# Two gate rows change heads in the order of a hybrid decoder block on eight cores

## The diff under test

Heads 2 and 4 now have a gate row between their second and third key steps, beside the two rows that every head of the first six has. So 11 rows, not 13, are left for heads 6 and 7: head 6 has one between its scores, four behind them, and none any more between T(6) and S(7,0); head 7 has one between its scores and five, not six, behind them. The point at which VectorE combines a head's maps stays at the same place behind the scores, and so do the openings of two memory cells; their row names shift. The first feature tile of the tokens, ("x", 0), stands in the stream of transfers behind gate(3,4), where it stood behind gate(3,2).

```diff
     for h in range(6):
         plan += [("S", h, 0), gate[0], ("S", h, 1)]
-        plan += [("K", h + 2, q) for q in range(4)] + [("T", h), gate[1]]
-        gate = gate[2:]
-    plan += [("S", 6, 0), gate[0], ("S", 6, 1)] + gate[1:5] + [("T", 6), gate[5]]
-    gate = gate[6:]
-    plan += [("S", 7, 0), gate[0], ("S", 7, 1)] + gate[1:7] + [("T", 7)]
+        keys = [("K", h + 2, q) for q in range(4)]
+        rows = 3 if h in (2,4) else 2
+        if rows == 3:
+            keys.insert(2, gate[1])
+        plan += keys + [("T", h), gate[rows - 1]]
+        gate = gate[rows:]
+    plan += [("S", 6, 0), gate[0], ("S", 6, 1)] + gate[1:5] + [("T", 6)]
+    gate = gate[5:]
+    plan += [("S", 7, 0), gate[0], ("S", 7, 1)] + gate[1:] + [("T", 7)]
...
-TOKENS_AFTER = {("gate", 3, 2): (0,), ("gate", 3, 7): (1,), **{("retV", d, 1): (d + 2,) for d in range(KT - 2)}}
+TOKENS_AFTER = {("gate", 3, 4): (0,), ("gate", 3, 7): (1,), **{("retV", d, 1): (d + 2,) for d in range(KT - 2)}}
...
     if kind == "gate":
-        return (200, 2550) if s[1:] in ((2, 5), (3, 4)) else None
+        return (200, 2550) if s[1:] in ((2, 7), (3, 5)) else None
...
-        cells += [(w_at + 4 * PITCH, ("gate", 2, 2), ("retU", 0), "kf", DA_HEADS),
-                  (hi_at, ("gate", 2, 3), ("retU", 1), "k_lo", DA_HEADS),
+        cells += [(w_at + 4 * PITCH, ("gate", 2, 4), ("retU", 0), "kf", DA_HEADS),
+                  (hi_at, ("gate", 2, 5), ("retU", 1), "k_lo", DA_HEADS),
...
-                elif kind == "gate" and n in ([2, 5], [3, 4]):
+                elif kind == "gate" and n in ([2, 7], [3, 5]):
                     combine(4 + n[0])
```

More of the change, by code:

```diff
@@ L1658, in _ @@
                     run(step)
-                elif step[0] == "K" and step[2] == 0 or step[0] == "gate" and step[1:] in ((2, 5), (3, 4)):
+                elif step[0] == "K" and step[2] == 0 or step[0] == "gate" and step[1:] in ((2, 7), (3, 5)):
                     run(step)
```

## What the kernel has to compute

```python
u = rmsnorm(h, norm_mix_g)
qa, ka, va, qr, kr, vr, gr_out, g_a, g_r = jnp.split(u @ w_in, SPLIT_POINTS, axis=-1)
y_da = diff_attention(qa, ka, va, lam, lam_init, head_g)      # 8 heads of 2 maps, causal, ALiBi
y_ret = head_rms(retention(qr, kr, vr)) * silu(gr_out)        # 4 heads
merged = sigmoid(g_a) * (y_da @ w_proj_da) + sigmoid(g_r) * (y_ret @ w_proj_ret)
h = h + merged @ w_out
h = h + square(relu(rmsnorm(h, norm_mlp_g) @ w_up)) @ w_down
out = rmsnorm(h, final_norm_g)                                # 1024 tokens + 16 meta tokens, width 1024
```

## Baseline

| what | value |
|---|---|
| median of 3 runs | 569.66 us (567.24 to 570.38) |
| profiled execution's own time | 569.48 us |
| its span, slowest core (core 2) | 567.6 us; the cores 556.1 to 567.6 us |
| mean granted TensorE clock | 0.980 on core 2, 0.988 to 0.998 on the others |
| busy on core 2 | TensorE 536.6 us (95%), VectorE 382.6 us (67%), ScalarE 319.5 us (56%) |
| DMA | 110.71 MB, mean 195 GB/s |

### Profiler output for the unedited kernel

One profiled execution on the slowest core, in us unless ns is written; L12 is line 12 of the kernel. 1 busy time (PEld: TensorE's weight loads), 2 busy tenths in 40 slices (PEclk: granted clock), 3 DMA queues, 4 the chain that ended last, 5 costly groups with the idle time before them and its releaser, 6 DMA issues.

```text
span 567.6 us, 7096 instructions; the slowest of 8 cores (556.1 to 567.6 us)
## 1 busy us (share of the span) xinstructions
PE 536.6 (95%) x2716; PEld 448.6 (79%) x2716; DVE 382.6 (67%) x508; ACT 319.5 (56%) x416; POOL 0.2 (0%) x4
## 2 busy tenths in 40 slices
PE   2999899999999999999899999999999899999995
PEld 1978576997897798777588888888888677888884
DVE  3897572283576777668767966524426779998985
ACT  4876363443336454555778655354326667867772
POOL 0000000000000000000000000000000000000000
PEclk9999899999999999996999999999999989999999
DMA  8999829014102312369646465474329999999981
GB/s 235 330 337 333 268 61 299 10 39 148 37 1 76 111 30 83 111 180 321 195 130 241 148 191 207 159 237 171 113 75 278 327 329 335 324 342 335 323 296 38
DMA packets 30530, 110.71 MB, mean 195 GB/s; under 512 B 3520, under 2 KB 3904, under 8 KB 30368
## 3 DMA queue, kind: packets, MB, share of 16 engines
q1 hardware_dynamic: 30352, 110.05, 59.9%
q10 hardware_dynamic: 144, 0.20, 0.1%
HBM read 109.71 MB, written 0.52 MB: 194 GB/s over the span
## 4 chain that ended last, share of the span: by engine, by line
PE 81%; DMA 6%; DVE 6%; ACT 4%; issue 2%; SPq 0%; DVEq 0%; ACTq 0%
PE psum L682 22%; PE psum L683 22%; PE psum L684 21%; DMA w_raw<-in_w 4%; PE psum L814 3%; PE psum L813 3%; PE psum L916 3%; PE psum L722 2%; DMA xt_raw<-in_xt 2%; PE psum L706 2%; PE psum L820 1%; DVE w_lo L670 1%; DVE xt_raw L1345 1%; PE psum L838 1%; ACT xt_hi L1053 1%
## 5 line engine op out<-in xcount | busy, mean ns | idle before, releaser
L670 DVE TENSOR_TENSOR w_lo<-w_raw,w_hi 128x1024 fp32r<-128x1024 f32 x170 | 199.2, 1219 | 46.3 <-ACT w_hi L1053 45.8
L1053 ACT ACTIVATE w_hi<-w_raw 128x1024 fp32r<-128x1024 f32 x170 | 174.6, 1057 | 78.5 <-DMA w_raw<-in_w 49.4
L682 PE MATMUL psum<-xt_hi,w_hi 128*128 128x348 f32 x192 | 63.4, 330 | 11.4 <-DVE xt_lo L1334 11.4
L683 PE MATMUL psum<-xt_lo,w_hi 128*128 128x348 f32 x192 | 62.5, 326 | 0.0
L684 PE MATMUL psum<-xt_hi,w_lo 128*128 128x348 f32 x192 | 62.4, 325 | 0.0
L682 PEld LDWEIGHTS psum<-xt_hi,w_hi 128*128 128x128 f32 x192 | 36.8, 192 | 12.8 <-issue 12.1
L682 PE MATMUL psum<-w_hi,xo_hi 128*128 128x512 f32 x84 | 36.8, 438 | 4.5 <-DVE w_lo L670 4.5
L1118 ACT ACTIVATE z<-z,few 128x1044 f32<-128x1044 f32 x16 | 18.7, 1167 | 35.2 <-DVE few L1413 31.6
L683 PEld LDWEIGHTS psum<-xt_lo,w_hi 128*128 128x128 f32 x192 | 36.7, 191 | 0.0
L684 PEld LDWEIGHTS psum<-xt_hi,w_lo 128*128 128x128 f32 x192 | 36.7, 191 | 0.0
L1408 DVE CUSTOM_DVE_ANT_0 z<-psum,bias 128x1044 f32<-128x1044 f32 x16 | 19.9, 1246 | 24.2 <-PE psum L814 24.1
(11 more groups left out here) (214 smaller groups left out, 1090.7 us busy)
## 6 DMA issues: line engine op xcount, KB each, us to landing
w_raw<-in_w SPq DMA_DIRECT2D x184, 512.0 KB, 13.9
xt_raw<-in_xt SPq DMA_DIRECT2D x8, 522.0 KB, 11.5
x_raw<-in_w SPq DMA_DIRECT2D x8, 512.0 KB, 6.3
decay<-in_decay SPq DMA_DIRECT2D x1, 1504.0 KB, 11.2
bias<-in_dist SPq DMA_DIRECT2D x1, 522.0 KB, 4.0
xo_raw<-in_xo SPq DMA_DIRECT2D x1, 512.0 KB, 16.7
xq<-in_x_own SPq DMA_DIRECT2D x1, 512.0 KB, 17.4
x_res<-in_x_own SPq DMA_DIRECT2D x1, 512.0 KB, 19.1
```

The costliest lines, as they stand in the source:

```text
L670: return engine.tensor_tensor(lo[:, :], raw[:, 0:lo.shape[-1]], hi[:, :].bitcast(F32), ALU.subtract)
L682: nc.tensor.matmul(out, st_hi, mv_hi, start=first, stop=False)
L683: nc.tensor.matmul(out, st_hi, mv_lo, start=False, stop=False)
L1053: return nc.scalar.activation(dst, src, func, scale=scale)
```

## Forecast, written ahead of the run

TensorE was taken to bound heads 0 to 5, weight-tile splits heads 6 and 7 for moments. Gains of 2.1 us waiting and 1.2 us clock, less 1.3 us new wait, gave 2.0 us: 567.6 us, range 563.5 to 572.0 us.

## Timing with the edit

The kernel now needs 0.63% more time.

Over 20 runs each the changed kernel took 572.71 us at the median and the kernel before 569.69 us: 3.0 us more, where 567.6 us was forecast, with 572.0 us as the upper end of the range. The ratio is 1.0063, with a 95% interval of 1.005 to 1.0075. The profiled execution of the changed kernel took 570.20 us and was one of its fastest.

A forecast was written before the change was run, and what follows sets the result against it.

The forecast's parts named there:

- run earlier, in heads where they only lengthen a full stretch: Heads 2 and 4: the two moved gate rows were to conserve TensorE's work, adding no wait there.
- re-planned splits: Weight tiles' splits in their new order: in the slower case they leave a TensorE wait of 2 us elsewhere.
- case for a slower kernel: New wait before S(7,0) loses half of 8 us to clock, splits leave 2 us wait: 573.7 us; slower chance 0.14.
- wait behind S(7,1): Near 278.6 us, TensorE waits for a gate row's low part; the 2.1 us of waiting were expected to go.
- 1.2 us forecast for the clock behind it: Behind S(7,1): the lower clock, 0.70 over four microseconds, was to go with the wait, gaining 1.2 us.
- new wait in front of S(7,0): With no row after T(6), TensorE stands some 1.3 us for ScalarE's copies of T(6).
- wait near 252 us: Around T(5) and S(6,0): the 1.23 us wait and half clock behind it were to stay, steps there being unchanged.

## Looking back

### Why the prediction was wrong

In what follows S(h,0) and S(h,1) are the scores of head h's two maps, T(h) turns its combined probabilities, and gate(g,k) is row k of the product for gate g. The forecast was 567.6 us, 2.0 us less than before. Measured were 572.71 us against 569.69 us, 3.0 us more. Over the stretch from the first scores of head 0 to the end of the retention, the mean of eight cores rose from 224.5 to 226.9 us, 2.4 us. The rest of the 3.0 us is not broken down; the time is that of the slowest core, and falls of the clock differ from core to core.

**The step that failed is that the two rows "run earlier, in heads where they only lengthen a full stretch".** The main cause of the slowdown is there. A third row in head 2 shifts every later row by one, and so the seam between the second and the third gate comes to lie around the first scores of head 4. gate(1,7) stands behind T(3), gate(2,0) one step later in the same two PSUM banks, and TensorE waits 0.67 us for ScalarE's copy of gate_out. On six of eight cores the granted clock then fell to 0.50. The stretch from T(3) to T(4) rose from 19.8 to 24.0 us where 1.4 us are work: 2.8 us lost in the mean, 5.1 us on three cores. In three other kernels with the same wait the mean loss in that stretch was 1.9 to 2.2 us. With both rows in heads 4 and 5 the seam lies apart, and the stretch took 21.2 us on all twelve undisturbed cores of two runs, which is its work alone. With one row moved, into head 2 or into head 4, the order is the same from head 5 on, and head 2 cost 2.7 us more up to the end of the retention, and 3.4 us more in the mean span of the cores on one chip (564.7 against 561.3 us).

**The re-planned splits cost another 1.4 us, which the forecast named only in its case for a slower kernel and left out of its sum.** The low part of the weight tile retV(2,0) moved behind VectorE's a_lo, which waits 4.56 us for ScalarE's table load, gate function and a_hi. TensorE's wait near 310 us, 0.70 to 1.92 us before (1.09 us in the mean of the eight cores), became 2.16 us, and 2.58 us on one core; behind it the clock fell on two cores, and before on none. T(7) to the end of the retention grew from 71.1 to 72.5 us in the mean. With that one operation put back the wait was at most 0.67 us, the clock fell on no undisturbed core there, and the stretch took 70.7 us. The Trainium skill, PSUM — Partial Sum Buffer, section Engine vs sequencer instructions, says that the queues of ScalarE and VectorE are strictly first in, first out. The trace agrees: the w_lo began at 311.56 us, right behind the a_lo, though its high part had been there since 305.85 us at the latest.

**The wait behind S(7,1), forecast to vanish with 2.1 us, was over-sized.** It fell from 2.08 to 1.55 us in two pieces, 0.53 us gained. VectorE still works low parts out one after another between the two combinations of probabilities. Nor were two tiles fewer to split enough: with the tokens' tile moved back behind gate(3,2), which now stands between the scores of head 7, the wait was 2.67 us, longer than before the change. What was gained there depends on the tile's later place. The 1.2 us forecast for the clock behind it were gained, and somewhat more: before, seven of eight cores fell there and took 18.0 us from S(7,0) to T(7), against 16.5 us on the one that did not, and with the change none fell there.

**The new wait in front of S(7,0), forecast as 1.3 us, was right:** 1.38 us on every core. From T(6) to S(7,0) it took 2.5 us, against 2.6 us with the row: taking the row out of there saved nothing. That it would bring the clock down had been named in the case for a slower kernel. It did so on one of the eight cores of the changed kernel, and on eleven of twelve undisturbed ones with the rows in heads 4 and 5, where head 4 had no fall. That case, 573.7 us with 4.0 us of clock lost behind this wait and a wait of 2 us elsewhere, comes near the measured 572.71 us by luck: its wait of 2 us elsewhere came, but the clock lost behind S(7,0) came on one core only, and the loss in head 4 was not in it.

**That the wait near 252 us, in front of S(6,0), and the clock behind it would stay was wrong, in the kernel's favour.** VectorE's low part ahead of the copies of T(5) came 1.5 us earlier against T(5), the wait in front of S(6,0) of up to 1.23 us went, and the stretch from T(5) to S(6,1) shrank from 7.6 to 6.1 us. In its timeline on core 2, ahead the kernel before, then the changed kernel:

```profile
249.88 1.23 DVE L670 TENSOR_TENSOR w_lo<-w_raw,w_hi 128x1024 fp32r<-128x1024 f32 x1 [2.84 <-ACT w_hi L1053]
251.02 1.24 DVE L1390 TENSOR_TENSOR kf<-psum,rbc 128x1044 f32<-128x1044 f32 x1
252.18 0.75 DVE L1487 TENSOR_SCALAR a_raw<-psum,few 128x64 f32<-128x64 f32 x4
```

```profile
252.16 1.23 DVE L674 TENSOR_TENSOR w_lo<-w_raw,w_hi 128x1024 fp32r<-128x1024 f32 x1 [1.23 <-ACT w_hi L1057]
253.30 1.24 DVE L1394 TENSOR_TENSOR kf<-psum,rbc 128x1044 f32<-128x1044 f32 x1
254.46 0.75 DVE L1491 TENSOR_SCALAR a_raw<-psum,few 128x64 f32<-128x64 f32 x4
```

T(5) begins at 249.3 us in the first and at 253.1 us in the second, so the low part starts 0.6 us after it in the one and 0.9 us before it in the other. The copies a_raw, which S(6,0) needs, end 3.6 us and 2.1 us behind the start of T(5). The gain is not a firm one: in the two kernels that differ from the changed one only in the place of the tokens' tile or of that one low part, a wait of 0.17 to 1.22 us stood there again on four of twelve undisturbed cores, and why is open.

**A wait of 1.0 us for gate_a was not foreseen, and cost nothing.** gate(2,7) and gate(3,0) had T(6) between them and now follow each other. TensorE stands 1.0 us for ScalarE's copy, and no longer 0.95 us in front of T(6) for the combined probabilities; S(6,1) to T(6) took 9.4 us before and 9.0 us after.

Without the wait in head 4, the wait in front of S(7,0) and the longer one in the retention nothing of the loss is left: a kernel with one row moved, into head 4, the row behind T(6) kept and the low part in its old place needed 221.6 us for the stretch, less than the 224.5 us before the change. In the mean span of undisturbed cores on one chip it was 2.8 us shorter than the kernel before (558.9 against 561.7 us). What that is worth in the time of the slowest core is open: in each of its runs two or four cores had a lower clock (in the traced one 0.81 for some 160 us), and it took 581.64 us there against 583.08 us.

### What to carry to other kernels

A filler step is free only if its own resources are: when rows of several sums share a pair of PSUM banks, look at where the last row of one and the first row of the next come to lie, and at what the engine that empties the banks does in between. Moving one step in an order from which others are derived moves all of them; compare the derived orders of every engine before and after (here one low part moved behind an operation that waits), since a swap there can cost more than the step was worth. Price a new wait of TensorE by what the trace shows behind such waits, too, not by its own length: 0.67 us cost 1.9 to 2.8 us in the means of four kernels.

### What the runs showed of the hardware

A wait of 0.67 us in a stretch that was otherwise without a gap was followed by half clock on six of eight cores, for so long that T(3) to T(4) took 1.5 us more on three of them and 4.5 us more on the other three. The same program with the same waits kept the full clock on two cores. Over the four kernels with this wait the clock fell behind it on 15 of 24 undisturbed cores; in five traces of the four kernels without it, on none of 30. The Trainium skill, TensorE: Matmul & The Clock Gate, section What's actually happening, says that the clock has two levels only and that the point of its switching is not the same from run to run. For these falls the trace agrees, with 0.50 inside them and 1.00 outside, and the cores of one execution differ too.

The traces also hold a third value, and the measurement decides: on two to four cores in most of the traces from the later chips, in neighbouring pairs (0 and 1, 2 and 3, 4 and 5, 6 and 7), the granted clock was 0.81 for about 160 us. TensorE was busy all the time from 100 to 150 us. Core 4 of the kernel with one row in head 4 and the low part put back (stretch, busy us per engine and number of instructions, granted clock, DMA share, GB/s):

```profile
100.00:150.00 50.00, 50.00 (x259) 44.67 (x258) 21.06 (x34) 16.47 (x22) 0.00 (x0) 0.81 0.20 66
```

Falls to 0.50 also tended to take each other's place. The wait of 1.38 us in front of S(7,0) was the same in all kernels with no row there. Behind it the clock fell on eleven of the twelve undisturbed cores of the kernels without a wait in head 4, on six of the seven that had that wait but no fall, and on four of the thirteen that had fallen there. The runs don't show why.
